# A decoder layer's input projection: 28 of its 35 column tiles computed in pairs from seven block products each

**Profiler page.** The page is one execution under the profiler, slowest core; times in us unless marked ns, Lnnn a source line. Parts: engine busy times, 40 slices in busy tenths (PEclk is TensorE's granted clock), DMA queues, the critical chain, the costliest instruction groups (busy, mean ns, idle before and its releaser), DMA issues. The chain is left out here.

```text
span 2062.3 us, 35250 instructions
## 1 busy us (share of the span) xinstructions
PE 1970.8 (96%) x14428; PEld 1882.3 (91%) x14428; DVE 811.9 (39%) x1553; ACT 639.1 (31%) x1156; POOL 795.9 (39%) x638
## 2 busy tenths in 40 slices
PE   7999999999997799999999899999999999999999
PEld 6999999989984578888999699999999999999799
DVE  3003511123333677885450657333333510322623
ACT  5112000124432467775011424232332400201423
POOL 2222432310000245454453127677777733322130
PEclk9999999999997799999999899999999999999999
DMA  7233342325535300002541022223333232322112
GB/s 250 63 93 123 70 153 87 103 81 210 205 128 201 114 1 2 2 2 68 147 157 52 21 114 74 80 82 102 107 97 92 93 101 84 122 90 58 38 42 83
DMA packets 173932, 195.31 MB, mean 95 GB/s; under 512 B 21688, under 2 KB 153874, under 8 KB 171186
## 3 DMA queue, kind: packets, MB, share of 16 engines
q1 hardware_dynamic: 165506, 135.71, 21.6%
q0 software_dynamic: 2304, 33.56, 4.2%
q10 hardware_dynamic: 6000, 24.31, 3.1%
HBM read 152.35 MB, written 45.39 MB: 96 GB/s over the span
## 5 line engine op out<-in xcount | busy, mean ns | idle before, releaser
L620 POOL CAST WS<-W 128x1024 fp32r<-128x1024 f32 (+1 forms) x89 | 89.1, 1002 | 690.1 <-PE proj_acc L612 282.6
L612 PE MATMUL proj_acc<-HH,WS 128*128 128x344 f32 x1680 | 315.3, 321 | 6.5 <-DVE HL L544 6.5
L2513 PE MATMUL banks<-ZR,WR 128*128 128x258 f32 x1976 | 293.8, 283 | 0.6 <-POOL WR L2434 0.6
L612 PEld LDWEIGHTS proj_acc<-HH,WS 128*128 128x128 f32 x1680 | 273.6, 188 | 6.6 <-DVE HL L544 6.5
L2513 PEld LDWEIGHTS banks<-ZR,WR 128*128 128x128 f32 x1976 | 261.8, 190 | 0.8 <-POOL WR L2434 0.8
L622 POOL TENSOR_TENSOR WS<-W,WS 128x1024 fp32r<-128x1024 f32 (+1 forms) x89 | 219.1, 2462 | 7.1
L2434 POOL TENSOR_TENSOR WR<-WQ,WR 128x512 fp32r<-128x512 f32 x114 | 172.2, 1517 | 99.2 <-ACT WR L2666 99.2
L2513 PE MATMUL banks<-HH,WR 128*128 128x258 f32 x1216 | 202.3, 283 | 3.5 <-issue 2.3
L2792 DVE TENSOR_TENSOR E<-E,banks 128x516 f32<-128x516 f32 x133 | 92.0, 692 | 237.6 <-PE banks L2513 234.7
L612 PE MATMUL proj_acc<-HL,WS 128*128 128x344 f32 x840 | 178.3, 321 | 0.0
L2513 PEld LDWEIGHTS banks<-HH,WR 128*128 128x128 f32 x1216 | 169.9, 189 | 4.0 <-issue 2.5
(11 more groups left out here) (510 smaller groups left out, 3916.7 us busy)
## 6 DMA issues: line engine op xcount, KB each, us to landing
W<-in_w_in SPq DMA_DIRECT2D x31, 512.0 KB, 4.0
gated_values<-E ACTq DMA_DIRECT2D x22, 516.0 KB, 2.9
WQ<-in_w_ffn_up SPq DMA_DIRECT2D x38, 256.0 KB, 2.9
WQ<-in_w_ffn_gate SPq DMA_DIRECT2D x38, 256.0 KB, 3.1
merge_gates<-E ACTq DMA_DIRECT2D x16, 516.0 KB, 2.7
E<-merge_gates SPq DMA_DIRECT2D x16, 516.0 KB, 3.9
W<-in_w_ffn_down SPq DMA_DIRECT2D x16, 384.0 KB, 3.2
W<-in_w_ffn_down SPq DMA_DIRECT2D x16, 320.0 KB, 3.1
```

The costliest lines, as they stand in the source:

```text
L612: last = k.nc.tensor.matmul(acc[:, s, n, 0:NW], k.WS[:, ws, part, c, :], src[:, c, n * NW:(n + 1) * NW], start=(c == 0 and part == 0 and s ...
L620: k.nc.gpsimd.tensor_copy(k.WS[:, ws, 0, 0:nk, :], w).then_inc(hi_done, 1)
L2513: last = nc.tensor.matmul(acc[:, b + h, 0:QN], k.WR[:, RING[j], part, c, :], src[:, c, h * QN:(h + 1) * QN], start=(c == 0 and part == 0 a ...
```

**Timings so far.**

- time, median of 3 runs: 2060.52 us
- profiled execution, its own time: 2064.1 us
- its span in the profile: 2062.3 us
- TensorE busy with matmuls: 1970.8 us (96%)
- VectorE, ScalarE, GpSimd busy: 811.9, 639.1, 795.9 us
- mean granted TensorE clock: 0.971
- HBM read, written: 152.35 MB, 45.39 MB

**Computes.**

```python
h = rms_norm(x, ln_mix_pre)
z = h @ w_in
sizes = [Q_DIM, 2 * KV_DIM, 2 * KV_DIM, 2 * KV_DIM, 3 * N_HEADS, 2 * GM_DIM, 2 * D_MODEL]
q, cmp, slc, win, gate, uv, mg = jnp.split(z, np.cumsum(sizes)[:-1].tolist(), axis=-1)
...
o_nsa, win_state = attend(q, gate, cmp, slc, win)
u, v = jnp.split(jax.nn.gelu(uv), 2, axis=-1)
v = layer_norm(v, gm_ln_g, gm_ln_b)
o_gm = u * chunk_spatial_mix(v, gm_ws, gm_bs)
g_a, g_b = jnp.split(jax.nn.sigmoid(mg), 2, axis=-1)
```

**Change tried.** The projection keeps the six key/value tiles and the gate tile as they were. The other 28 tiles (v, u, q and merge gates) become 14 pairs: a pair's 256 weight columns and 1,024 features, and the features' 1,032 tokens, are each cut into quarters, and seven products of quarters, 24 matmuls of 258 tokens each, replace two tiles of 72 matmuls of 344 tokens. VectorE forms the four token-side combinations while the key/value tiles run, GpSimd forms the four weight-side combinations for every pair, and VectorE recombines the products with seven additions to a pair. The RMS factor goes into the tokens ahead of the products. Since the combinations take the room in SBUF where the keys, values, queries and the spatial mixing's results lay, the queries and these results are stored during the projection, the keys and values too, and the keys and values come back during the compression. The compression's first weights (`w1`) are loaded behind the fourth product of the last pair; its prompt rows lie elsewhere. RING, BANK, `quarter` and `two`, which the FFN used, are moved ahead of `project` unchanged.

```diff
...
+        tp = acc[:, 6:8, :]
+        slot = [acc[:, b:b + 2, 0:QN] for b in BANK]
+        ring = (2, 3, 0, 1, 2, 3, 0)
...
-        users = ([("kv", i) for i in range(6)] + [("gate", 0)] + [("v", i) for i in range(4)] + [("u", i) for i in range(4)]
-                 + [("q", 0), ("gm", 0), ("gm", 1), ("q", 1), ("gm", 2), ("gm", 3), ("q", 2), ("q", 3)]
-                 + [("g", i) for i in range(16)])
...
+        zf, zr, hh = k.Zf, k.ZR, k.HH
+        b11, b21, b22 = quarter(zf, 0, 0), quarter(zf, 1, 0), quarter(zf, 1, 1)
+        T1, T2, T3, T4 = quarter(zf, 0, 1), quarter(zf, 0, 0, 8), quarter(zf, 1, 0, 8), quarter(zf, 1, 1, 8)
+        T1h, T2h, T3h = quarter(zr, 0, 1, 8), quarter(zr, 0, 0, 16), quarter(zr, 0, 1, 16)
+        highs = [quarter(hh, 0, 0), quarter(hh, 0, 1), T1h, T2h, quarter(hh, 1, 0), T3h, quarter(hh, 1, 1)]
+        lows = [quarter(zr, 0, 0), quarter(zr, 1, 0), quarter(zr, 0, 1), quarter(zr, 0, 0, 8), quarter(zr, 1, 1), quarter(zr, 1, 0, 8),
+                quarter(zr, 1, 1, 8)]
+        A11, A12, A21, A22 = range(4)
+
+        pairs = ([("v", 0), ("v", 2), ("u", 0), ("u", 2), ("q", 0), ("q", 2)] + [("g", 2 * i) for i in range(8)])
+        NU = len(pairs)
+        outs = [(og[:, i, :], og[:, i + 1, :]) if kind in ("v", "u") else (SL, GU) for kind, i in pairs]
...
+                    a = {"v": V0 + i * P, "u": U0 + i * P, "g": (GB0, GA0)[i // 8] + (i % 8) * P}[kind]
+                    sp.dma_start(k.WQ[:, q], weight(rows, a)).then_inc(w_in[q], 16)
+
+            sp.dma_start(k.kept, k.Z[:, 0:DC * N]).then_inc(spilled, 16)
...
+            for v in range(NU):
+                sp.wait_ge(*((w_lo, 7 * v - 4) if v else (split_done, 5)))
+                quarters(v, A21)
+                if v:
+                    sp.wait_ge(w_lo, 7 * v - 3)
+                quarters(v, A11)
+                if v:
+                    sp.wait_ge(w_lo, 7 * v - 2)
+                quarters(v, A12)
+                if v:
+                    sp.wait_ge(w_lo, 7 * v)
+                quarters(v, A22)
...
+                if v == 9:
+                    sp.wait_ge(gated, NG)
+                    sp.wait_ge(smp, NG)
...
+                if v == 10:
+                    sp.wait_ge(k.spilled, 32)
+                    sp.wait_ge(stage_stored[0], 96)
                     for dst, src in prompt_rows(k):
                         sp.dma_start(dst, src).then_inc(k.prompt_in, 16)
-                    sp.wait_ge(gated, NG)
-                    sp.wait_ge(smp, NG)
-                    for i, n in enumerate("kv"):
-                        sp.dma_start(k.w1[:, i], g[f"cmp_w1_{n}"].rearrange("(c p) m -> p c m", p=P)).then_inc(k.w1_in, 16)
...
+            sp.wait_ge(product, 7 * (NU - 1) + 4)
+            for i, n in enumerate("kv"):
+                sp.dma_start(k.w1[:, i], g[f"cmp_w1_{n}"].rearrange("(c p) m -> p c m", p=P)).then_inc(k.w1_in, 16)
...
+            def low(v, j):
+                a = (A11, A12, A21, A11, A12, None, A22)[j]
+                src = S3 if a is None else k.WQ[:, a]
+                pool.wait_ge(w_hi, 7 * v + (j + 1))
+                nc.gpsimd.tensor_tensor(k.WR[:, ring[j], 1], src, k.WR[:, ring[j], 0].bitcast(F32), ALU.subtract).then_inc(w_lo, 1)
...
+            for v in range(NU):
+                low(v, 0)
+                if v == 0:
+                    low(0, 1)
+                    pool.wait_ge(stage_stored[1], 160)
+                    sum3(0)
+                else:
+                    sum3(v)
+                    low(v, 1)
+                sum1(v)
+                sum2(v)
+                low(v, 2)
+                sum4(v)
+                for j in range(3, 7):
+                    low(v, j)
+                if v == 10:
+                    pool.wait_ge(k.spilled, 32)
                     gather_rows(k, pool, 0)
...
-            for u, x in enumerate(users):
-                kind, i = x
...
+            def block_product(v, j):
+                b = BANK[j]
+                pe.wait_ge(w_lo, 7 * v + (j + 1))
+                for c in range(4):
+                    for part, src in ((0, highs[j]), (0, lows[j]), (1, highs[j])):
+                        for x in range(2):
+                            last = nc.tensor.matmul(acc[:, b + x, 0:QN], k.WR[:, ring[j], part, c, :], src[:, c, x * QN:(x + 1) * QN],
+                                                    start=(c == 0 and part == 0 and src is highs[j]), stop=(c == 3 and part == 1))
+                last.then_inc(product, 1)
+
+            def turn_v(i):
+                pe.wait_ge(acted, i + 1)
+                for t in range(TT):
+                    last = nc.tensor.transpose(mixing[:, t * P:(t + 1) * P], og[:, i, t * P:(t + 1) * P], k.ident[:])
+                last.then_inc(vt_done, 1)
+
+            def mix(i):
+                for t in range(TT):
+                    last = nc.tensor.matmul(mixing[:, t * P:(t + 1) * P], vtok[:, t, i * P:(i + 1) * P], wT[:, i, :],
+                                            start=True, stop=True)
+                last.then_inc(gm_done, 1)
...
+                        pe.wait_ge(h.lo_done, c + 1)
+                    last = chunk(u, c)
+                last.then_inc(mm_done, 1)
+                if u == 0:
                     spread()
-                    continue
-                if j >= 2:
...
-                split_tile(k, acc, u % 2, j % 2, k.HH, k.HL, DC).then_inc(mm_done, 1)
...
+            for c in range(DC):
+                chunk(6, c).then_inc(eaten, 1)
+                if c == 1:
+                    turn(18, P, tmp[:, 1, :])
+
+            pe.wait_ge(built, 5)
+            block_product(0, 0)
+            pe.wait_ge(wraw_in, 16)
...
+            block_product(0, 1)
+            pe.wait_ge(gate_ready, 1)
...
+            block_product(0, 4)
...
+            for v in range(1, NU):
+                if v in (1, 2, 3, 6, 7, 8):
+                    pe.wait_ge(taken, 7 * v - 1)
+                if v in (1, 2):
+                    turn_v(2 * v - 2)
...
+                elif v in (6, 7):
+                    pe.wait_ge(v_ready, 1)
+                    mix(2 * v - 12)
...
+                pe.wait_ge(taken, 7 * v - 3)
+                block_product(v, 0)
...
+                block_product(v, 1)
+                pe.wait_ge(taken, 7 * v - 1)
...
+                block_product(v, 2)
+                pe.wait_ge(taken, 7 * v)
+                block_product(v, 3)
+                pe.wait_ge(copied, v + 1)
+                block_product(v, 4)
+                pe.wait_ge(taken, 7 * v + 1)
+                block_product(v, 5)
+                pe.wait_ge(taken, 7 * v + 2)
+                block_product(v, 6)
 
...
+            def finish(v, o):
+                kind, i = pairs[v]
+                i += o
+                x = outs[v][o]
+                act.wait_ge(taken, 7 * v + (4, 7)[o])
+                if kind == "g":
+                    nc.scalar.activation(x, x, ACT.Sigmoid).then_inc(acted, 1)
+                    act.wait_ge(acted, 2 * v + o + 1)
+                    act.dma_start(k.gates[:, i * N:(i + 1) * N], x).then_inc(stored[o], 16)
...
+                    act.dma_start(k.q_spill[:, i, :], x[:, 0:T]).then_inc(stored[o], 16)
...
+            for v in range(NU):
+                if v:
+                    finish(v - 1, 1)
...
+                nc.scalar.activation(two(p1), slot[0], ACT.Copy).then_inc(copied, 1)
+                high(v, 4)
...
+                act.wait_ge(product, 7 * v + 5)
+                if v < NU - 1:
+                    high(v + 1, 0)
+                finish(v, 0)
+                if v < NU - 1:
+                    act.wait_ge(product, 7 * v + 6)
+                    high(v + 1, 1)
+                    act.wait_ge(product, 7 * v + 7)
+                    high(v + 1, 2)
+                    high(v + 1, 3)
+            finish(NU - 1, 1)
...
+            def scaled_chunk(c):
+                x = k.XA[:, c, :]
+                nc.vector.scalar_tensor_tensor(out=x, in0=x, scalar=k.gains[:, 0, c:c + 1], in1=k.R1[:], op0=ALU.mult,
+                                               op1=ALU.mult).then_inc(scaled_x, 1)
...
+            def t_difference(i, to, a, b):
+                if i:
+                    dve.wait_ge(t_sum, i)
+                nc.vector.tensor_tensor(to, a, b, ALU.subtract).then_inc(t_sum, 1)
...
+            def add(to, a, b):
+                nc.vector.tensor_tensor(two(to), two(a), b, ALU.add).then_inc(taken, 1)
...
+            def mixed(i):
+                dve.wait_ge(gm_done, i + 1)
...
+                nc.vector.tensor_tensor(x, x, bs[:, i, :].unsqueeze(1).to_broadcast([P, TT, P]), ALU.add).then_inc(added, 1)
+                dve.wait_ge(added, i + 1)
+                dve.wait_ge(acted, 5 + i)
+                nc.vector.tensor_tensor(og[:, i, 0:T], og[:, i, 0:T], mixing, ALU.mult).then_inc(gated, 1)
...
+            evacuate(0)
+            dve.wait_ge(spilled, 16)
+            dve.wait_ge(h.lo_done, DC)
+            for c in range(4):
+                scaled_chunk(c)
```

(257 more changed lines are left out.)

438 lines of the change are left out of this document (218 added, 220 removed).

**After the run.** New time over old: 0.9915, so faster.

The kernel after the change takes 2043.39 us, the median of four runs (2039.88 to 2044.99), against 2060.57 us before (2059.18 to 2061.72): a ratio of 0.9915 with a 95% interval of 0.9897 to 0.9932, or 17.2 us less. The runs after the change spread over 5 us, those of before over 2.5 us. The four runs after the change stand in the order of their mean granted clock, from 0.970 in the fastest to 0.965 in the slowest, and the slowest, of 2044.99 us, is the profiled one.

What follows compares the result with a forecast made beforehand. TensorE was taken to bound the projection: 14 pairs gain 33 us, less 4 us of layer-norm and mixing waits and 3 us at the compression's entry, net 26 us. Forecast 2034 us, between 2025 and 2048.

Steps and rivals of the forecast that it cites:

- The price of a pair: Projection: a pair costs 20.35 us as in the FFN, against 22.73 us for two tiles, gaining 2.38 us, 33 over 14.
- VectorE's additions and GpSimd's weight work fit beside TensorE: Projection pairs: GpSimd's combinations and VectorE's seven additions fit beside TensorE, as in the FFN (15.2 and 7.7 us a pair).
- The waits of the layer norm and the mixing: Projection: 4 us lost where VectorE's normalisation and mixing share banks and time with the recombination.
- The hand-over to the first pair: Projection, from the gate tile to the first pair: the sum held no term of its own for it.
- The token-side combinations: Key/value part of the projection: they fall into VectorE's idle 11.6 us a tile.
- The entry of the compression: Start of the compression: 3 us lost because w1 (2 MB, 8 us) is asked for only about 8.7 us before the end.
- The strongest way to a slower kernel: Layer-norm and mixing hand-overs: five TensorE gaps with clock falls, some 8 us each, and late w1 give 2066 us; slower: 0.03.

**Why the prediction was right, and which term was mis-sized.**

The main cause of the measured outcome: 28 tiles that took 11.37 us each are 14 pairs of 20.22 us, because seven block products do the work of eight and TensorE alone sets the pace. That is 14 x (22.73 - 20.22) = 35.1 us less. With an eighth product put back in every pair (the last one computed twice), a pair took 23.08 us and the kernel 2078.4 us, slower than the 2060.6 us of before. About half of the 35.1 us was given back inside the projection, which ended 17.2 us earlier in the profiled executions; the median time fell by as much, from 2060.57 to 2043.39 us.

- **The price of a pair** was forecast at 20.35 us from the FFN of the same kernel, which uses the same form. It was 20.22 us. Right, and so was the step that VectorE's additions and GpSimd's weight work fit beside TensorE in a plain pair: GpSimd is busy 66 of 101 us there, and TensorE never waits.
- **The waits of the layer norm and the mixing**, forecast at 4 us, are the term that was mis-sized most. They came to 9.7 us in one wait at the head of pair 6, and the clock fell in it: TensorE stood idle from 253.4 to 263.1 us, the granted clock over 21 us there was 0.76, and the first mixing took 3.73 us against 1.95 us, 1.8 us more. That makes 11.5 us. Moving the mixing one pair later, with the same work, removed the wait and the dip and brought the kernel to 2035.6 us.
- **What made it large**: the 4 us took no account of GpSimd working beside VectorE. Nine normalising steps took 10.2 us, against 4.2 us before, when GpSimd was idle beside them; three affine steps took 6.65 us, against 3.5 us when GpSimd's work of two pairs was cut to one column. With that cut the wait fell from 9.7 to 4.6 us. The other 4.6 us are put down to order, which the timeline shows but no run isolates: VectorE's affine steps stand between the additions of pair 5, and each addition waits for its product. The warning stood in the trace of before: a weight split of GpSimd took 6.68 us in place of 2.40 us where it met an affine step of 4.41 us.
- **The hand-over to the first pair** was put at nothing in the sum. TensorE waited 1.2 and 1.3 us for ScalarE around the gate tile's transposes, and 48 matmuls behind them took 8.77 us, against 5.93 us at the full clock: 5.3 us. The two waits are the change's, and fell to 0.5 us when the gate tile's transposes were put behind the third product. The granted clock of that stretch was 0.88, 0.94, 0.94 and 1.00 in the traces of four kernels that keep these waits, so the 2.8 us of the clock are not a fixed price, and the profiled run with 0.88 is the dearest of the four.
- **The token-side combinations** were said to fall into VectorE's idle time. They did: VectorE is busy 47 of 80 us there. But the key/value part, which the sum left unchanged, ended 4.8 us later: the gate tile was evacuated at 121.29 us, against 116.48. ScalarE, whose order got longer, let TensorE wait twice for 1.5 us, because a store of the keys stood ahead of a copy and had to wait for the next tile; the six waits for such copies came to 4.2 us, against 1.5 us before. Another 1.4 us are the transposes of one tile that stood behind the gate tile before, and 0.7 us were there before the first transposes. With the copies ahead of the stores, the six waits fell to 1.7 us and the gate tile was evacuated 2.0 us earlier, while the time of that kernel, with the edit to the gate tile's transposes too, fell by 2.2 us, less than the runs can tell.
- **The entry of the compression** was forecast 3 us longer for the late weights. It was not: from the last addition's start to the compression's first instruction are 2.7 us, against 3.2 us from the last evacuation before; the 0.5 us between them is the shorter last instruction, 0.69 against 1.23 us. The stage was 150.3 us long against 151.2 us, so the keys and values brought back cost nothing that can be seen.
- **The strongest way to a slower kernel** was a gap on TensorE with a fall of the clock at each hand-over. The mechanism is real. It came once in full, at the head of pair 6, and once in part, in pair 0, not five times.

Of the gain, 35.1 - 17.2 = 17.9 us are to be explained. The losses are 11.5 us at the head of pair 6, 5.3 us in pair 0, and in the key/value part 2.7 us of waits and the 0.7 us before them: 20.2 us. Two things gave some back. The transposes of the four v tiles added 5.7 us before (12.80 us from tile to tile, against 11.37) and 3.7 us after (22.17 and 21.98 us for pairs 1 and 2, against 20.22), and the entry of the compression gave 0.5 us. That leaves 17.7 us; the 1.4 us of transposes moved ahead count neither way.

The Trainium skill's page "SBUF — State Buffer", section "Who interferes with whom", says that a VectorE instruction with two SBUF inputs contends with a GpSimd instruction that reads SBUF, that tensor_scalar can enter a mode that contends too, and that the later of the two blocks until the first is done. The traces agree. In the trace of before, the weight split that started with an affine step of 4.41 us took 4.28 us longer than the one that met no such step. After the change, VectorE's additions from PSUM, one input in SBUF, took 0.69 us all along, while the affine step with both inputs in SBUF went from 1.22 to 2.26 us, a normalising step from 0.54 to 1.48 us, and GpSimd's from 1.3 to 2.24 us.

**What to carry to other kernels.**

Where the limit is TensorE and a form with fewer products already runs in the same kernel, its price can be read there (here 20.35 us, against 20.22 measured); what the new place adds must be summed step by step, above all work whose durations were measured while another engine was idle. Ask of each two-input VectorE step what GpSimd will do beside it after the change, and give a long VectorE chain a whole pair of slack before TensorE needs its result. A single wait of 9.7 us cost more than its length here, 11.5 us, since the clock fell in it.

**What the runs showed of the hardware that was not expected.**

- The granted clock over about 21 us at the head of pair 6 followed the length of one wait: 0.76 after 9.7 us (in two kernels), 0.85 after 6.9 us (over 22.5 us), 0.92 after 4.6 us, and 1.00 where no wait was longer than 1.23 us.
- The same two waits of 1.2 and 1.3 us, 0.7 us of transposes apart, left the granted clock of pair 0 at 0.88, 0.94, 0.94 or 1.00 in the traces of four kernels.
- Matmuls of 258 tokens follow each other every 120 ns (101.0 us for 840), those of 344 tokens every 158 ns (170.5 us for 1,080), both at the full clock: 25% fewer tokens take 24% less time, so cutting the matmuls shorter costs almost nothing at these lengths.
